# Convolution taps of two spans spread over two projection sweeps, span scaling moved into attention, output projection split from the weight split

## The diff under test

Taps: spans 0 and 1 are put into one list (`early_taps`) and handed out by `run(n)` with counts per place. 14 of span 0 start within pair 0 of the first sweep, and the first sweep gets 165 entries (150 before); a tile of the second sweep gets 9, 9, 4, then 6 and at last 5 (7 before); 16 are left for the end of the second sweep and what follows it (28 followed it before). Tap 0 of spans 1 and 2 (four instructions each) goes to ScalarE, and of span 2 only tap 0 lies ahead of the attention.

Scaling: the reciprocals and products of spans 0 and 1 go into the first two sample steps of the attention (steps 8 and 9), their SiLU into step 13. `copy_rows(2)` comes ahead of `root(1)`, and the first scores no longer wait for `root_ready` 2.

Rows: pair 1's rows are loaded ahead of the second half of the `u` weights, normalised ahead of their split, and turned on TensorE between the two halves; the high part of a pair's rows is copied from `h_full` in one instruction per two chunks.

Output: tile 0 gets its own high buffer and is split in the last attention step; its projection waits chunk by chunk for the low weights and comes ahead of `variance(2)`.

```diff
+    s_hi_first = put("s_hi_first", [P, KC, P], F32R, Z2 + 66560)
...
+        SCALE_STEP = phases[1][3]
+        SILU_STEP = phases[3][3] + 1
...
             load_x(1)
+            for part in range(2):
+                c = NQKV + DC * part + 256
+                sp.dma_start(wu_block[1][:, :, 256 * part:256 * part + 256], w_view[:, 0:KC - 1, c:c + 256]).then_inc(wu_loaded[1], 16)
...
             def x_out(p, i):
...
+                for c in range(2):
+                    k = 2 * i + c
+                    last = act.activation(h_full[s][:, k, :], bank(turn_bank(p, i))[:, 256 * c:256 * (c + 1)], ACT.Identity, ...)
                 last.then_inc(t_free[n % 2], 1)
+                act.wait_ge(t_free[n % 2], n // 2 + 1)
+                act.activation(h_hi[s][:, rows, :], h_full[s][:, rows, :], ACT.Copy).then_inc(h_hi_ready, 1)
+
+            def first_tap(s):
+                o, n = SPANS[s]
+                for c in range(CC):
+                    act.activation(c_t[s][:, c, :], a_t[:, c, o:o + n], ACT.Identity, scale=taps[:, c, 0:1],
+                                   bias=cols[:, ROW_CB + c:ROW_CB + c + 1]).then_inc(conv_done[s], 1)
...
-            wu_high(0)
-            wu_high(1)
+            wu_high(0, 0, KC)
+            square_x(1)
+            norm_x(1)
+            wu_high(1, 0, 3)
             sigmoid(0, 0)
             sigmoid(0, 1)
-            square_x(1)
-            norm_x(1)
...
+            wu_high(1, 3, KC)
+            for i in range(4):
+                x_out(1, i)
...
             for q in range(NT - 2, NT):
-                if q == NT - 1:
-                    silu_span(0)
...
+            act.wait_ge(u_gated, CC * NPAIR)
+            first_tap(2)
             squares(1)
+            copy_rows(2)
             root(1)
-            silu_span(1)
-            copy_rows(2)
...
+                    if s == SILU_STEP and h == 0:
+                        silu_span(0)
+                        silu_span(1)
+                    if s == STEPS - 1 and h == 0:
+                        tile_high(0)
...
             first_u(0)
+            for i in range(4):
+                turn_x(1, i)
             first_u(1)
...
-            mod_step(2, 2, ada2[2], 3)
-            mod_step(2, 3, ada2[3], 3)
+            for k in range(2, 6):
+                mod_step(2, k, ada2[k], 3)
             mean(1)
-            for k in range(4, 6):
+            for k in range(6, KC):
                 mod_step(2, k, ada2[k], 3)
             variance(1)
-            for k in range(6, KC):
-                mod_step(2, k, ada2[k], 3)
...
-            pe.wait_ge(root_ready, 2)
+            pe.wait_ge(root_ready, 1)
...
             mean(2)
-            variance(2)
...
+                    if q == 0 and half == 0:
+                        pe.wait_ge(w_lo_ready, k + 1)
...
-            pe.wait_ge(w_lo_ready, KC)
+            project_out(0, 0)
+            project_out(0, 1)
+            variance(2)
...
+            early_taps = [(0, i) for i in range(CC * TAPS)] + [(1, i) for i in range(CC, CC * TAPS)]
+            taps_made = [0]
+
+            def run(n):
+                for s, i in early_taps[taps_made[0]:taps_made[0] + n]:
+                    tap(s, i)
+                taps_made[0] += n
...
+            TILE_TAPS = ((3, 3, 3), (3, 3, 3), (1, 2, 1), (2, 3, 1), (2, 3, 1), (2, 3, 1), (2, 3, 1), (2, 3, 1), (2, 3, 1), (2, 3, 0))
             for q in range(NT):
...
-                tile_taps(q, 0, 2)
+                run(TILE_TAPS[q][0])
...
-                tile_taps(q, 2, 5)
+                run(TILE_TAPS[q][1])
                 rotate_cos(q)
-                tile_taps(q, 5, PER_TILE)
+                run(TILE_TAPS[q][2])
+                if q == NT - 1:
+                    low_out(q - 1, 0)
+                    low_out(q - 1, 1)
                 rotate_sum(q)
-                if q == 8:
-                    scale_span(0)
...
+            low_out(NT - 2, 2)
+            run(2)
             for i in range(3):
                 low_out(NT - 1, i)
-            some_taps(1, A_TAPS[NPAIR - 1][1] + PER_TILE * NT, CC * TAPS)
...
+            run(len(early_taps) - taps_made[0])
             centre(1)
-            some_taps(2, 0, AHEAD * CC)
-            scale_span(1)
+            AHEAD = 1
...
+                def step_scale(m):
+                    if SCALE_STEP <= s < SCALE_STEP + 2:
+                        (scale_recip, scale_chunks)[m](s - SCALE_STEP)
...
                 step_taps(0)
+                step_scale(0)
                 maximum_of(n + 3)
                 step_taps(1)
+                step_scale(1)
+                if s == STEPS - 1:
+                    tile_low(0)
...
-            centre(2)
             for k in range(3, KC):
                 low_weights(k)
-            tile_low(0)
             tile_low(1)
+            centre(2)
+            tile_low(2)
...
-            scale_span(2)
...
             gate_mix(0)
-            tile_low(2)
+            scale_recip(2)
+            scale_chunks(2)
```

More of the change, by code:

```diff
@@ L189, in encoder_layer @@
     sq_c = [put(f"sq_c{i}", [P, CC, SPANS[i][1]], F32, o) for i, o in enumerate((Z2 + 32768, Z1 + 20480, Z1 + 45056))]
-    rt_c = [put(f"rt_c{i}", [P, SPANS[i][1]], F32, o) for i, o in enumerate((Z2 + 36864, Z1 + 27648, Z2 + 88064))]
-    rs_c = [put(f"rs_c{i}", [P, SPANS[i][1]], F32, o) for i, o in enumerate((Z2 + 37888, Z1 + 30208, Z2 + 90624))]
+    rt_c = [put(f"rt_c{i}", [P, SPANS[i][1]], F32, o) for i, o in enumerate((Z2 + 70656, Z1 + 27648, Z2 + 88064))]
+    rs_c = [put(f"rs_c{i}", [P, SPANS[i][1]], F32, o) for i, o in enumerate((Z2 + 70656, Z1 + 30208, Z2 + 90624))]
     x_again = put("x_again", [P, 2, D], F32, Z1 + 32768)
@@ L308, in encoder_layer @@
         win_lo_ready = sem("win_lo_ready")
+        h_hi_ready = sem("h_hi_ready")
         h_lo_ready = sem("h_lo_ready")
@@ L481, in tile_parts, with s_high @@
             return t_mix[:, :, P * q:P * (q + 1)], t_c[s][:, :, o:o + P]
+        def s_high(q):
+            return s_hi[:, q % 2, :, :] if q else s_hi_first[:, :, :]
         block = ctx.enter_context(nc.Block())
@@ L508, in _ @@
                 sp.dma_start(wu_block[0][:, :, 256 * part:256 * part + 256], w_view[:, :, c:c + 256]).then_inc(wu_loaded[0], 16)
[L509 to L512, removed]
             def load_x(p):
@@ L526, in _ @@
             load_x(1)
+            for part in range(2):
+                c = NQKV + DC * part + 256
+                sp.dma_start(wu_block[1][:, :, 256 * part:256 * part + 256], w_view[:, 0:KC - 1, c:c + 256]).then_inc(wu_loaded[1], 16)
+                sp.dma_start(wu_block[2][:, :, 256 * part:256 * part + 256], w_view[:, KC - 1:KC, c:c + 256]).then_inc(wu_loaded[1], 16)
             sp.dma_start(gains[:, 0, :], q_norm[0].partition_broadcast(P)).then_inc(gains_loaded, 16)
@@ L768, in norm_x, with first_x_out @@
                     act.activation(x_in[:, a, :], x_in[:, a, :], ACT.Copy, scale=rs_x[:, a:a + 1]).then_inc(x_normed, 1)
+            def first_x_out(i):
+                n = turn_at["x", 0] + i
+                g = group(pair(0))
+                act.wait_ge(t_ready[n % 2], n // 2 + 1)
+                for out in (h_full, h_hi):
+                    for c in range(2):
+                        k = 2 * i + c
+                        last = act.activation(out[H_SLOT[0]][:, k, :], bank(turn_bank(0, i))[:, 256 * c:256 * (c + 1)], ACT.Identity,
+                                              scale=a1[:, k, g:g + 1], bias=mod[:, SHIFT1 + k, g:g + 1])
+                last.then_inc(t_free[n % 2], 1)
             def x_out(p, i):
@@ L772, in x_out @@
                 g = group(pair(p))
+                s, rows = H_SLOT[p], slice(2 * i, 2 * i + 2)
                 act.wait_ge(t_ready[n % 2], n // 2 + 1)
@@ L775, in x_out, with wu_high @@
                     act.wait_ge(h_kept, 32)
[L776 to L780, removed]
-                last.then_inc(t_free[n % 2], 1)
-            def wu_high(h):
+                for c in range(2):
+                    k = 2 * i + c
+                    last = act.activation(h_full[s][:, k, :], bank(turn_bank(p, i))[:, 256 * c:256 * (c + 1)], ACT.Identity,
+                                          scale=a1[:, k, g:g + 1], bias=mod[:, SHIFT1 + k, g:g + 1])
+                last.then_inc(t_free[n % 2], 1)
+                act.wait_ge(t_free[n % 2], n // 2 + 1)
[5 more added lines that the diff above has]
+                                   bias=cols[:, ROW_CB + c:ROW_CB + c + 1]).then_inc(conv_done[s], 1)
+            def wu_high(h, first, last):
                 act.wait_ge(wu_loaded[h], (32, 64)[h])
-                for k in range(KC):
+                for k in range(first, last):
                     act.activation(wu_hi[h][k][:, :], wu_raw[h][k], ACT.Copy).then_inc(win_hi_ready, 1)
@@ L844, in _ @@
             act.wait_ge(scale_ready, 1)
-            x_out(0, 0)
-            x_out(0, 2)
-            wu_high(0)
-            wu_high(1)
+            first_x_out(0)
+            first_x_out(2)
+            wu_high(0, 0, KC)
```

(141 more changed lines are left out.)

## What the kernel has to compute

```python
def encoder_layer(x, c, ...):
    mod = silu(c) @ ada_w + ada_b                       # six rows of shift, scale, gate
    h = rms_norm(x, norm_mix) * (1 + scale1) + shift1
    q, k, v, u = split(h @ w_in)
    q = rope(rms_norm(q, q_norm)); k = rope(rms_norm(k, k_norm))
    attn_out = softmax(q k^T / 8) v                     # per sequence
    val, gate = split(u)
    a = val * sigmoid(gate)
    y = depthwise_conv31(a) + conv_b                    # 31 taps, 512 channels
    conv_out = silu(layer_norm(y, conv_ln_g, conv_ln_b))
    x = x + gate1 * (concat(attn_out, conv_out) @ w_out)
    h2 = rms_norm(x, norm_ffn) * (1 + scale2) + shift2
    return x + gate2 * expert_choice_ffn(h2)
```

## Baseline

| | before |
|---|---|
| median of 3 runs | 1518.62 us |
| the profiled execution: its own time | 1517.66 us |
| its span | 1515.9 us |
| TensorE busy (share of the span) | 1396.0 us (92%) |
| VectorE busy | 1117.3 us (74%) |
| ScalarE busy | 864.2 us (57%) |
| first sweep, about | 39 to 185 us |
| second sweep, about | 185 to 315 us |
| attention, about | 348 to 559 us |
| output projection and router, about | 574 to 720 us |
| experts | the rest |

### Its profile

One profiled execution on the slowest core, in us unless ns is written; L12 is line 12 of the kernel. 1 busy time (PEld: TensorE's weight loads), 2 busy tenths in 40 slices (PEclk: granted clock), 3 DMA queues, 4 the chain that ended last, 5 costly groups with the idle time before them and its releaser, 6 DMA issues.

```text
span 1515.9 us, 28195 instructions
## 1 busy us (share of the span) xinstructions
PE 1396.0 (92%) x10521; PEld 1085.4 (72%) x10521; DVE 1117.3 (74%) x1579; ACT 864.2 (57%) x1467; POOL 196.5 (13%) x201
## 2 busy tenths in 40 slices
PE   3899998668999989997599999999999999999996
PEld 1888987527888867775377777777777777777774
DVE  1566878978978987347777878778787787877874
ACT  2755345437777774224465676656766567665671
POOL 0000023300000001221102111121111211112100
PEclk8899999879999999999699999999999999999998
DMA  9622201503000001325879888898888988889851
GB/s 360 234 84 84 84 1 57 199 24 113 2 2 2 2 29 44 137 112 207 297 249 322 289 282 297 276 321 290 286 294 274 318 296 284 296 274 318 295 184 18
DMA packets 114311, 285.57 MB, mean 188 GB/s; under 512 B 10693, under 2 KB 16937, under 8 KB 110664
## 3 DMA queue, kind: packets, MB, share of 16 engines
q1 hardware_dynamic: 106568, 263.73, 49.5%
q0 software_dynamic: 7680, 20.98, 5.8%
HBM read 261.61 MB, written 23.07 MB: 188 GB/s over the span
## 4 chain that ended last, share of the span: by engine, by line
PE 80%; DVE 9%; ACT 4%; POOL 3%; DMA 2%; issue 1%; SPq 0%; DVEq 0%; ACTq 0%; POOLq 0%
PE banks L1545 13%; PE banks L1550 12%; PE banks L1570 11%; PE banks L1546 11%; PE banks L1428 6%; PE banks L1244 5%; PE banks L1359 5%; PE banks L1384 4%; PE banks L1369 4%; DVE c_t L1791 3%; POOL rot L666 2%; ACT qk L831 1%; PE banks L1221 1%; DMA ada<-in_ada_w 1%; PE banks L1161 1%
## 5 line engine op out<-in xcount | busy, mean ns | idle before, releaser
L2145 DVE TENSOR_TENSOR low<-raw,high 128x1024 fp32r<-128x1024 f32 x384 | 447.8, 1218 | 1.0
L1065 ACT ACTIVATE high<-raw 128x1024 fp32r<-128x1024 f32 x384 | 380.6, 1052 | 9.4 <-issue 8.5
L1791 DVE SCALAR_TENSOR_TENSOR c_t<-a_t,taps,c_t 128x256 f32<-128x256 f32 (+2 forms) x360 | 221.6, 673 | 0.3
L1545 PE MATMUL banks<-high,x_hi 128*128 128x512 f32 x512 | 208.4, 407 | 0.0
L1546 PE MATMUL banks<-high,x_lo 128*128 128x512 f32 x512 | 200.0, 391 | 0.0
L1550 PE MATMUL banks<-low,x_hi 128*128 128x512 f32 x512 | 158.4, 390 | 1.1 <-DVE low L2145 1.1
L1545 PEld LDWEIGHTS banks<-high,x_hi 128*128 128x128 f32 x512 | 96.1, 188 | 32.9 <-issue 13.6
L1570 PE MATMUL banks<-raw,xs_t 128*32 128x256 f32 x2048 | 118.7, 384 | 0.0
L1550 PEld LDWEIGHTS banks<-low,x_hi 128*128 128x128 f32 x512 | 96.0, 188 | 22.5 <-DVE low L2145 1.5
L1546 PEld LDWEIGHTS banks<-high,x_lo 128*128 128x128 f32 x512 | 96.2, 188 | 17.4
L1916 DVE TENSOR_REDUCE negmax<-banks 128x1 f32<-128x1024 f32 (+1 forms) x80 | 84.1, 1056 | 28.5 <-PE banks L1359 28.2
(11 more groups left out here) (249 smaller groups left out, 2690.5 us busy)
## 6 DMA issues: line engine op xcount, KB each, us to landing
raw<-in_w_gate SPq DMA_DIRECT2D x128, 512.0 KB, 4.5
raw<-in_w_up SPq DMA_DIRECT2D x128, 512.0 KB, 5.7
raw<-in_w_down SPq DMA_DIRECT2D x64, 1024.0 KB, 4.9
ada<-in_ada_w SPq DMA_DIRECT2D x24, 1024.0 KB, 7.9
x_in<-in_x_prompt SPq DMA_DIRECT2D x4, 1024.0 KB, 7.2
w_out_sb<-in_w_out SPq DMA_DIRECT2D x1, 4096.0 KB, 12.9
x_again<-in_x_prompt SPq DMA_DIRECT2D x4, 1024.0 KB, 5.7
out_prompt<-x SPq DMA_DIRECT2D x8, 512.0 KB, 2.6
```

The source lines that it names most:

```text
L1065: act.activation(high[c % RING][:, :], raw[ph][:, k, :], ACT.Copy).then_inc(hi_ready, 1)
L1545: pe.matmul(bank(b + h), s_hi_k, w_high[:, half], start=(k == 0), stop=False)
L1791: dve.scalar_tensor_tensor(out=c_t[s][:, c, :], in0=a_t[:, c, bass.ds(k + o, n)], scalar=taps[:, c, bass.ds(k, 1)], in1=c_t[s][:, c, :], o ...
L2145: dve.tensor_tensor(low[ph][:, k, :], raw[ph][:, k, :], high[c % RING][:, :].bitcast(F32), ALU.subtract).then_inc(lo_ready, 1)
```

## Timing with the edit

Change in run time: -1.5%.

The changed kernel takes 1497.07 us (median of 4 runs, 1494.17 to 1498.35) against 1519.24 us before in the same series (1518.37 to 1520.2): 22.2 us less, a ratio of 0.9851 with a 95% interval of 0.9834 to 0.9868. The profiled execution is the slowest of the four, 1498.35 us with a span of 1496.6 us, so the two traces differ by 19.3 us and not by 22.2 us.

The account below looks back on a forecast made before the run. The prediction took TensorE to set the time, with the change acting where it stands idle. Its terms, 6 + 18 + 7 - 9 = 22 us less, gave 1496 us, between 1486 and 1508.

Parts of the forecast that it names:

- First sweep: Start of the first sweep: pair 1's low rows ready in time, ending a 6.7 us TensorE wait; 6 us off.
- Second sweep to attention: Between second sweep and attention: fewer taps, scaling and SiLU moved away, earlier low parts; together 18 us off.
- the taps at 7.4 us: Before the attention: 14 VectorE taps instead of 28, at 0.53 us each; 7.4 us less.
- the scaling in tile 8 at 3.2 us: Second sweep, tile 8: a reciprocal of 1.74 us and its products leave the chain; about 3.2 us in all.
- earlier low parts at 3 us: Second sweep, tile 8: its low parts come earlier, saving some 3 us.
- the second scaling with its SiLU at 5 us: Before the first exponential: it no longer stands behind the second scaling and a 2.5 us SiLU; another 5 us off.
- Attention: Inside the attention: moved SiLU and scaling and four added taps cost TensorE time; 9 us added.
- finds about 2.6 us of slack in a step of 11.8 us, so TensorE loses about 4 us: Attention: SiLU of both spans with two table loads, some 7 us, partly fits ScalarE's slack; about 4 us lost.
- The scaling in the sample steps: Attention, short sample steps: scaling placed there costs about 4 us.
- The four added taps: Attention: four taps added there cost about 1 us.
- Behind the attention: Behind the attention: the 4.1 us wait before the variance goes, tile 0's projection fills the weight split; 7 us off.
- The way to end slower: Attention: VectorE limits all 16 prompt steps, scaling and SiLU stall TensorE 14 us; 1525 us; slower given chance 0.03.

## Looking back

### Why the prediction was right, and where two of its sizes were off

The forecast was 1496 us between 1486 and 1508, and the kernel took 1497.07 us. The main cause of the 22.2 us is the shorter way from the second sweep to the attention, 24.1 us less in the trace, and the largest single gain that lasts is the halved run of taps: with 14 taps put back behind the sweep, all else as changed, the kernel took 1506.18 us, 9.1 us more. With pair 1's rows late again it took 6.1 us more, with the variance back ahead of the output projection 4.0 us more, with the modulation steps in the old order 2.4 us more (its interval doesn't exclude less). With scaling and SiLU of the two finished spans back ahead of the attention it took 1495.65 us, 1.4 us less, within noise. These five sum to 20.2 of the 22.2 us (9.1 + 6.1 + 4.0 + 2.4 - 1.4), though single distances need not add up.

The places and the directions were right. That the total came within 1.1 us of the forecast is in part luck: by the traces the way to the attention gave 7.5 us more than its term, and the other terms together came out about 10 us worse than forecast (1.8 us in the first sweep, 4.3 us in the attention, 2.2 us behind it, and 1.9 us in the router and the experts, for which there was no term).

- First sweep: 6 us off was forecast, from a wait of 6.7 us for the low rows of pair 1. With those rows late again the kernel took 6.1 us more, but from before to after the trace has only 4.2 us: the rows are in time now, and in place of the old wait TensorE stands 2.4 us for a gating that VectorE makes behind early taps, and 1.4 us later in the sweep where it was 0.3 us. That price of the added taps was in no term.
- Second sweep to attention: 18 us off was forecast; the trace shows 25.5 us (1.4 + 24.1). The sum took the taps at 7.4 us, the scaling in tile 8 at 3.2 us, earlier low parts at 3 us and the second scaling with its SiLU at 5 us. The taps are 7.4 us in VectorE's row but more in the time, because the mean behind them is made at a lower clock after a longer stand: the centring waits 3.32 us for it before the change and 1.35 us after (3.80 us with the 14 taps put back), so the term was 9.4 us. Tile 8's scaling is 2.9 us and the earlier low parts are 3.2 us, as forecast. The second scaling, its SiLU and the copy of the modulation rows behind them are 7.0 us instead of 5 us: with all of them back ahead of the attention the first weighing of values came 9.9 us later, 2.9 us of it in tile 8. The other 3.0 us, in the second sweep and between centring and first weighing, were in no term; the steps of the modulation and the four taps per span that went to ScalarE act there. With the modulation steps alone put back the first weighing came 2.1 us later; the taps on ScalarE were not tried alone.
- Attention: 9 us on was forecast, and 13.3 us came. The step that failed is "finds about 2.6 us of slack in a step of 11.8 us, so TensorE loses about 4 us". In a kernel that leaves the SiLUs out the steps there are 11.84 us apart, with them the interval is 19.74 us: 7.9 us lost for 7.1 us of ScalarE. The idle time of ScalarE in a step is in pieces ahead of its exponentials and copies, the longest 1.23 us (440 to 452 and 472 to 484 us); a block put in at one point delays the next exponential by its whole length, the next scores wait for that exponential, and TensorE, stopped for 5.46 us, runs on at half clock (granted 0.50 from 462 to 466 us). The scaling in the sample steps cost about 5.0 us where 4 were forecast. The four added taps, put at 1 us, cost nothing: with scaling and SiLU back ahead of the attention, added taps included, the attention takes 200.3 us against 200.2 us before.
- Behind the attention: 7 us off was forecast, the trace shows 4.8 us, and the kernel with the variance back ahead of the projection took 4.0 us more. The wait of 4.1 us did go, but the variance still has to be made on TensorE; it stands behind tile 0's projection now, where it takes 4.5 us instead of 6.2 us. The router's stretch behind the projection got 1.7 us longer, which no term held.
- The way to end slower, VectorE as the limit of all 16 prompt steps, didn't come about: it has 37.13 of 40 us there instead of 36.82 us, and the steps stay 11.84 us apart.

The Trainium skill (ScalarE: Activation LUTs, section "What ACT_TABLE_LOAD costs") gives a switch of tables as a load of about 1283 ns and a drain of about 1380 ns. The trace agrees on the load, 1.28 us; it shows no drain here: the load at 453.27 us begins 0.02 us after the copy ahead of it ends (452.18 + 1.07 us), and the first SiLU begins 0.02 us after the load. The measurement decides: a switch took 1.30 us in this kernel.

### What to carry to other kernels

Work that fits the idle share of an engine fits a tight loop only if it fits the gaps one by one: here two table loads and eight small instructions in one block of 7.1 us on ScalarE cost the loop 7.9 us, while four taps more on VectorE, spread over the 16 prompt steps, cost it nothing that can be seen. When work is moved off one critical stretch, price the stretch that receives it with the same care; here 9.9 us were saved and 13.2 us paid, by the traces. And a wait of TensorE can be worth more than its length where the matmuls behind it come at the lower clock: 7.4 us of taps taken away shortened the way to the attention by 9.8 us.

### What the runs showed of the hardware that was not expected

Behind a stand of 5.46 us the granted clock was 0.50 in a loop that otherwise holds 1.00, and it was back at 0.96 in the window of 466 to 470 us. In the thin sample steps the clock fell with waits that were shorter still, the longest 1.48 us: with the scaling inside them it was 0.50 from 428 to 432 us, behind a stretch of 4 us in which TensorE was busy for 2.19 us. The load of `w_out` runs at the same time; at 432 to 436 us it still runs, with the clock back at 0.97. With the scaling back ahead of the attention the clock is 1.00 in these steps, and the load has ended by then. Windows of the changed kernel:

```profile
424.00:428.00 4.00, 2.19 (x12) 1.62 (x14) 2.91 (x9) 2.33 (x13) 0.00 (x0) 0.67 0.30 57
428.00:432.00 4.00, 4.00 (x28) 3.20 (x26) 1.07 (x4) 2.16 (x11) 0.00 (x0) 0.50 1.01 416
432.00:436.00 4.00, 3.83 (x38) 3.14 (x36) 1.61 (x4) 2.94 (x14) 0.00 (x0) 0.97 1.03 417
```
